# Half 0 of the first layer as a pipeline of recurrence units, with fewer early gate/up units

## What was changed

- `EARLY` goes from 11 to 9 gate/up units.
- The first four norm blocks are written out step by step, and the other four follow between pieces of the mixer.
- The units of half 0 come from `even`: the recurrence input of a unit is projected two units ahead, its convolution one unit ahead; the Sqrt activations come in pairs of units. Seven cycles (0 to 6) run beside norms 4 to 7 and outputs 0 to 3; the last pieces stand between the first of the early gate/up steps.
- The units of half 1 come from `even_beside`, at steps 20 to 56 of the gate/up sequence; half 1's norms at steps 5 to 20.
- Weights of the mixer come in 20 pieces of 128 columns instead of four of 256 and four of 384.
- One tap of the convolution with its bias is computed by ScalarE from PSUM; VectorE does the other three.
- The multiplication by the gain after a mixer or network no longer needs the reciprocal root; that goes into the residual addition.
- The gelu result has a scratch buffer of its own, and one Exp on one column stands at ScalarE's start.

```diff
-EARLY = 11
 SETUP_PARTS = 3
+EARLY = 9
+SHARED = 8
+MIXER = range(NTMP, NTMPALL)
+HIGH = range(NTMP + EARLY // 2, NTMPALL)
...
         self.banks_for_mixer_alone()
-        norms = self.blocks([("n", 0, 0, b) for b in range(NB)], lag=2, ahead=3, gain=(PRE_MIX, 0), parts=SETUP_PARTS)
-        for _ in range(NB // 2 + 2):
-            next(norms)
+        head = [self.item("n", 0, 0, b) for b in range(4)]
+        for it in head:
+            self.hload(it)
+            if it.b == 0:
+                self.set_gain(PRE_MIX, 0)
+            self.take_xt(it)
+        self.pre1(head[0])
+        self.pre2(head[0])
+        self.add("setup", part=0)
+        self.pre1(head[1])
         self.weights_from = len(self.steps)
-        self.room = range(NTMP, NTMPALL)
-        units = self.even_units(0, [(j, t) for t in range(2) for j in range(4)])
-        for i in range(4):
-            for piece in units.pop(0):
-                piece()
-                next(norms, None)
-            if i == 0:
-                self.add("constants")
-                self.set_gain(POST_MIX, 0)
-                self.set_gain(PRE_FFN, 0)
-                self.set_gain(POST_FFN, 0)
-
-        self.room = range(NTMPALL - 10, NTMPALL)
-        for piece in units.pop(0):
-            piece()
-        self.banks_for_mixer_and_outputs()
-        outs = self.blocks([("o", 0, 0, b) for b in range(4)])
-        pieces = [piece for unit in units for piece in unit]
-        pieces.pop(0)()
+        self.add("pause")
+        self.add("pause")
+        self.pre2(head[1])
+        self.turned(head[0])
+        self.pre1(head[2])
+        self.pre2(head[2])
+        self.add("pause")
+        self.add("pause")
+        self.pre1(head[3])
+        self.pre2(head[3])
+        self.turned(head[1])
+        self.turned(head[2])
+        self.turned(head[3])
+        self.add("setup", part=1)
+        self.add("setup", part=2)
+        self.weights_rest = len(self.steps)
+        self.add("wri")
+        late = self.blocks([("n", 0, 0, b) for b in range(4, NB)], lag=2, ahead=4)
+        outs = self.blocks([("o", 0, 0, b) for b in range(4)], lag=2, ahead=4)
+        rooms = [MIXER] * 4 + [HIGH] * 4
+        scans = [0, 0, 1, 1, 2, 0, 1, 1, 2]
+        norm_at = [5, 6, 7.5, 8.5, 9.5, 10.5, 11.5]
+        out_at = [28 + 2 * k for k in range(7)]
+        done = 0
+        cycle = 0
+        pieces = self.even(0, [(j, t) for t in range(2) for j in range(4)], rooms, scans)
+        for cost in pieces:
+            if cost is None:
+                cycle += 1
+                if cycle == 3:
+                    self.set_gain(POST_MIX, 0, ("ysc", self.n["ysc"]))
+                    self.set_gain(PRE_FFN, 0)
+                if cycle == 5:
+                    self.banks_for_mixer_and_outputs()
+                if cycle == 7:
+                    break
+                continue
+            done += cost
+            while norm_at and done >= norm_at[0]:
+                norm_at.pop(0)
+                next(late, None)
+            while out_at and done >= out_at[0]:
+                out_at.pop(0)
+                next(outs, None)
         for _ in outs:
-            pieces.pop(0)()
-            pieces.pop(0)()
+            pass
         self.banks_for_mixing()
-        self.add("mask")
-
-
         first = [(hc, 0) for hc in range(EARLY)]
         second = [(hc, 1) for hc in range(EARLY)]
         rest = [(hc, tile) for hc in range(EARLY, HC) for tile in range(2)]
         self.gated_units = {}
         n = 2 * EARLY
-        self.beside((0, 0), first, [(self.run(pieces), len(pieces), 0, n - 8)], stop=n - 8)
+        self.beside((0, 0), first, [((c for c in pieces if c is not None), 9, 0, SHARED)], stop=SHARED)
         self.banks_for_outputs()
-        outs = self.blocks([("o", 0, 0, b) for b in range(4, NB)], lag=3)
-        self.beside((0, 0), first, [(outs, 8, n - 8, n)], start=n - 8)
+        outs = self.blocks([("o", 0, 0, b) for b in range(4, NB)], lag=3, ahead=4)
+        self.beside((0, 0), first, [(outs, 8, SHARED, n)], start=SHARED)
         self.banks_for_mixing()
         self.room = range(NTMP)
-        norms = self.blocks([("n", 0, 1, b) for b in range(NB)])
-        pieces = [p for unit in self.even_units(1, [(j, t) for j in range(4) for t in range(2)]) for p in unit]
-        self.beside((0, 0), second + rest, [(norms, NB + 3, 0, 14), (self.run(pieces), len(pieces), 14, 48)], stop=48)
+        norms = self.blocks([("n", 0, 1, b) for b in range(NB)], lag=3, ahead=3)
+        self.beside((0, 0), second + rest, [(norms, NB + 4, 5, 20), (self.even_beside(1), 48, 20, 56)], stop=56)
         self.set_gain(PRE_MIX, 1)
-        left = self.beside_outputs((0, 0), second + rest, ("o", 0, 1), ("d", 0, 0), start=48)
+        self.set_gain(POST_FFN, 0)
+        self.add("constants")
+        self.add("mask")
+        left = self.beside_outputs((0, 0), second + rest, ("o", 0, 1), ("d", 0, 0), start=56)
         self.set_gain(POST_MIX, 1)
...
-    def even_units(self, half, order):
-
-        p = functools.partial
-        lru = [Step(half=half, j=j, t=t) for j, t in order]
-        sc = [Step(half=half, j=j, t=t) for j, t in order]
-        units = []
-        for i in range(len(order) + 1):
-            l, c = (lru[i], sc[i]) if i < len(order) else (None, None)
-            old = lru[i - 1] if i else None
-            pieces = []
-            if l:
-                opens = i == 0 or order[i][0] != order[i - 1][0]
-                pieces += [p(self.lru_head, l, opens), p(self.sc_cg, c, opens), p(self.sc_hs, c)]
+    def even(self, half, order, rooms, scans):
+
+
+
+        units = [Step(half=half, j=j, t=t, room=r) for (j, t), r in zip(order, rooms)]
+        self.ein = {}
+        n = len(units)
+        waiting = []
+        for i in range(n + 1):
+            yield None
+            cur = units[i] if i < n else None
+            nxt = units[i + 1] if i + 1 < n else None
+            after = units[i + 2] if i + 2 < n else None
+            if i == 0:
+                self.lru_xa(cur)
+                yield 1
+                self.lru_xa(nxt)
+                yield 1
+                self.sc_cg(cur)
+                yield 1
+                self.add("lru_conv", s=cur)
+                self.lru_xcb(cur)
+                self.sc_hs(cur)
+                yield 1
+            if cur:
+                self.lru_ri(cur)
+                yield 0.25
+                self.add("lru_gate", s=cur)
+            if nxt:
+                self.add("lru_conv", s=nxt)
+            if cur:
+                if i:
+                    self.sc_cg(cur)
+                    yield 1
+                self.lru_exp(cur)
+                self.add("lru_ix", s=cur)
+            if nxt:
+                self.lru_xcb(nxt)
+            if cur and i:
+                self.sc_hs(cur)
+                yield 1
+            for u in waiting[:scans[i]]:
+                self.lru_scan(u)
+                self.lru_out(u)
+                waiting.pop(0)
+                yield 0
+            if after:
+                self.lru_xa(after)
+                yield 1
+            if i % 2 and cur:
+                for u in units[i - 1:i + 1]:
+                    self.add("lru_sqrt", s=u)
+                    waiting.append(u)
+                for u in units[i - 1:i + 1]:
+                    self.lru_ga(u)
+                    yield 1
+            if cur:
+                self.sc_out(cur)
+                yield 1
+
+    def even_beside(self, half):
+
+        self.ein = {}
+        units = [Step(half=half, j=j, t=t, room=range(NTMP)) for j in range(4) for t in range(2)]
+        for i in range(len(units) + 1):
+            cur = units[i] if i < len(units) else None
+            old = units[i - 1] if i else None
+            if cur:
+                self.lru_xa(cur)
+                yield 1
             if old:
-                pieces.append(p(self.lru_tail, old))
-            if l:
-                pieces += [p(self.sc_out, c), p(self.lru_gates, l)]
+                self.add("lru_sqrt", s=old)
+                self.lru_ga(old)
+                yield 1
+            if cur:
+                self.add("lru_conv", s=cur)
             if old:
-                pieces.append(p(self.lru_ga, old))
-            if l:
-                pieces.append(p(self.add, "lru_gate", s=l))
-            if old:
-                pieces.append(p(self.lru_out, old))
-            units.append(pieces)
-        return units
+                self.lru_scan(old)
+                self.lru_out(old)
+            if cur:
+                self.sc_cg(cur)
+                yield 1
+                self.sc_hs(cur)
+                self.lru_xcb(cur)
+                yield 1
+                self.sc_out(cur)
+                yield 1
+                self.lru_ri(cur)
+                self.add("lru_gate", s=cur)
+                self.add("lru_ix", s=cur)
+                self.lru_exp(cur)
+                yield 1
 
...
-    def lru_head(self, s, opens):
-        if opens:
```

(169 more changed lines are left out.)

14 lines of the change are left out of this document (5 added, 9 removed).

## The program it belongs to

```python
hn = rms_norm(h, norm_mix_pre[0])
z = hn @ w_in                                   # 1024 -> 5 x 512
xa, ga, bg, cg, hs = split(z)
xa = causal_dwconv(xa, conv_w) + conv_b         # 4 taps
r, i = sigmoid(xa @ w_r + b_r), sigmoid(xa @ w_i + b_i)
log_a = -8 * r * softplus(-lam)
b = sqrt(-expm1(2 * log_a)) * (i * xa)
ya = linear_scan(exp(log_a), b) * gelu(ga)
yb = bg * causal_dwconv(cg * hs, sc_conv_w)     # 3 taps
m = concat(ya, yb) @ w_out
h = h + rms_norm(m, norm_mix_post[0])
f = (silu(hf @ w_gate) * (hf @ w_up)) @ w_down  # hf = rms_norm(h, ...), hidden 2816
h = h + rms_norm(f, norm_ffn_post[0])
```

## Baseline

| quantity | value |
|---|---|
| time, median of three executions | 1463.7 us |
| span of the profiled execution's slowest core (core 4) | 1464.6 us |
| spans of the eight cores | 1452.3 to 1464.6 us |
| TensorE busy | 1337.5 us (91%) |
| VectorE busy | 593.5 us (41%) |
| ScalarE busy | 510.0 us (35%) |
| GpSimd busy | 216.6 us (15%) |
| mean granted TensorE clock, core 4 | 0.966 |
| chain that ended last: share of PE, ACT, issue | 83%, 6%, 4% |

### Profiler output for the unedited kernel

How to read it: one execution, slowest core, us unless ns; L and a number is a source line. 1 busy time by engine, 2 the same in 40 slices (tenths; PEclk the granted TensorE clock), 3 DMA queues, 4 the chain that set the end, 5 groups by cost and what they waited for, 6 DMA issues and landing times.

```text
span 1464.6 us, 18714 instructions; the slowest of 8 cores (1452.3 to 1464.6 us)
## 1 busy us (share of the span) xinstructions
PE 1337.5 (91%) x6448; PEld 610.4 (42%) x6448; DVE 593.5 (41%) x826; ACT 510.0 (35%) x773; POOL 216.6 (15%) x492
## 2 busy tenths in 40 slices
PE   2887897888989999999999998999999999999996
PEld 1333343433434444444444444444444444444443
DVE  3665443455546333542336233532346222212122
ACT  4655554457765232322115133322124111111110
POOL 3102012100002211201103113001112002000000
PEclk9899898999999999999999999999999999999999
DMA  8999448733446822983447824963456536954032
GB/s 189 205 168 187 95 111 190 156 66 58 73 86 201 190 92 101 178 146 65 82 92 210 177 88 118 175 110 58 87 128 187 134 113 144 173 101 85 1 115 87
DMA packets 50924, 183.88 MB, mean 126 GB/s; under 512 B 5904, under 2 KB 6032, under 8 KB 50576
## 3 DMA queue, kind: packets, MB, share of 16 engines
q0 software_dynamic: 28368, 102.38, 42.6%
q1 hardware_dynamic: 22320, 80.26, 16.3%
q10 hardware_dynamic: 144, 0.05, 0.0%
HBM read 251.48 MB, written 33.55 MB: 195 GB/s over the span
## 4 chain that ended last, share of the span: by engine, by line
PE 83%; ACT 6%; issue 4%; DMA 3%; DVE 3%; POOL 1%; ACTq 0%; SPq 0%; POOLq 0%; DVEq 0%
PE psum L787 39%; PE psum L852 21%; PE psum L796 11%; PE psum L840 7%; DMA WORK<-x 2%; PE psum L820 2%; PE psum L862 2%; ACT L926 1%; DVE WORKB L1039 1%; DMA wring<-w_sc 1%; DVE psum L1025 1%; DVE WORK L1029 1%; POOL STAT L1188 1%; ACT WORKB L910 0%; PE psum L804 0%
## 5 line engine op out<-in xcount | busy, mean ns | idle before, releaser
L787 PE MATMUL psum<-XN,wring 128*128 128x512 bf16 x2816 | 650.5, 386 | 27.0 <-DVE A L1045 14.6
L787 PEld LDWEIGHTS psum<-XN,wring 128*128 128x128 bf16 x2816 | 277.5, 99 | 365.5 <-issue 53.2
L852 PE MATMUL psum<-wring,A 128*128 128x512 bf16 x1408 | 307.3, 379 | 1.0 <-DVE A L1045 1.0
L1045 DVE TENSOR_TENSOR A<-A,psum 128x512 bf16<-128x512 bf16 x176 | 120.7, 686 | 323.7 <-PE psum L787 323.6
L900 ACT ACTIVATE A<-psum 128x512 bf16<-128x512 f32 x176 | 105.0, 597 | 390.9 <-PE psum L787 390.7
L796 PE MATMUL psum<-XN,wring 128*128 128x512 bf16 x896 | 222.9, 400 | 9.4 <-DMA wring<-w_sc 5.0
L852 PEld LDWEIGHTS psum<-wring,A 128*128 128x128 bf16 x1408 | 137.0, 98 | 163.4 <-issue 1.5
L1025 DVE SCALAR_TENSOR_TENSOR psum<-psum,STAT,GAIN 128x1024 f32<-128x1024 f32 x64 | 82.7, 1293 | 297.4 <-POOL STAT L1188 297.4
L881 ACT ACTIVATE WORKB<-psum 128x1024 bf16<-128x1024 f32 x64 | 65.5, 1024 | 344.0 <-PE psum L852 255.0
L796 PEld LDWEIGHTS psum<-XN,wring 128*128 128x128 bf16 x896 | 89.8, 102 | 122.5 <-issue 30.6
L840 PE MATMUL psum<-wring,Y 128*128 128x512 bf16 x512 | 117.8, 384 | 6.0 <-DVE WORK L1029 5.9
(11 more groups left out here) (113 smaller groups left out, 607.3 us busy)
## 6 DMA issues: line engine op xcount, KB each, us to landing
wring<-w_gu POOLq DMA_DIRECT2D x88, 512.0 KB, 13.9
hbuf<-WORK SPq DMA_DIRECT2D x48, 512.0 KB, 3.0
WORK<-hbuf SPq DMA_DIRECT2D x48, 512.0 KB, 4.2
wring<-w_dn POOLq DMA_DIRECT2D x44, 512.0 KB, 6.2
WORK<-x SPq DMA_DIRECT2D x32, 512.0 KB, 7.1
wring<-w_outs POOLq DMA_DIRECT2D x20, 512.0 KB, 5.1
wring<-w_sc POOLq DMA_DIRECT2D x12, 768.0 KB, 17.1
out<-WORK SPq DMA_DIRECT2D x16, 512.0 KB, 2.9
```

What stands on the lines that cost most here:

```text
L787: ins = e.matmul(ps(s.bank), lhsT=W[:, c, s.up * P:(s.up + 1) * P], rhs=XN[s.half][:, c, toks(s.tile)], start=(c == 0), stop=(c == KC - 1))
L852: ins = e.matmul(ps(it.pair + q), lhsT=A[:, c, blk(it.b)], rhs=W[:, c % 2, q * NT:(q + 1) * NT], start=(c == 0), stop=(c == HC - 1))
L1045: e.tensor_tensor(out=a, in0=a, in1=ps(s.bank), op=ALU.mult).then_inc(sems["up"], 1)
```

## A guess before measuring

TensorE, busy 91% of the span, was taken to set the end. Terms of 12, 3, 4 and 6 us made 25 us; less 8 us, 17 us were left: 1446 us, range 1430 to 1462 us.

## Measured

Change in run time: -5.4%.

The kernel after takes 1386.5 us (median of four, 1385.6 to 1387.5 us) against 1463.6 us; the ratio is 0.9461 with a 95% interval of 0.9415 to 0.9506. It is 77 us faster. The profiled execution has a span of 1385.0 us on its slowest core (core 3).

The account below looks back on a forecast made before the run.

Parts of the forecast that it names:

- The budget ended at 260 us: Windows up to 260 us: TensorE idles 73.6 us there, 18 us of it start-up; the reachable loss was summed from these.
- The forecast of 17 us: Whole kernel: gains of 25 us, less 8 us for DMA share and fewer early units, leave 17 us.
- The unit at about 11 us, 12 us in all: First tile's recurrence units: about 11 us each instead of 13.9, 3 us on each of four, 12 us.
- 3 us for the first projection: Start of the kernel: smaller weight pieces bring the first projection, put at 36 us, some 3 us forward.
- The 18 us of start-up "that every order has": Start of the kernel: 18 of TensorE's 73.6 us idle up to 260 us are start-up under any order.
- the unit and the outputs together: Recurrence units 12 us; projections between outputs 0 to 3 fill part of their waits, 4 us.
- ScalarE becomes the next limit: Recurrence units: ScalarE gains one 0.7 us pass per unit and loses half its Sqrt table loads (1.28 us each).
- "6 us" for half 1's norms: 240 to 260 us: norms start five slots into early gate/up, matmuls cover x's 18.34 us load; 6 of 8.7 us idle.
- The 8 us taken off for DMA and for fewer early units: DMA share 1.02 at 60 to 80 us, and nine early units hide less of outputs 4 to 7: 8 us off.
- "the same bytes": 60 to 80 us, DMA share 1.02: a shorter mixer needs the same bytes sooner; part of the 8 us off.
- The strongest way to the other side: Full DMA engines deliver no earlier; scratch buffers and table swaps hold half 1's mixer back: 1469 us; slower had 0.09.

## Looking back

### Why the prediction had the direction right and the size wrong

**The main cause.** The kernel became 77 us faster mainly because the work of the recurrence units (one group of 128 channels in one tile of 512 positions) was put in another order. A core takes its positions in two halves, half 0 and half 1. Before, a short bf16 copy that TensorE waits for stood directly behind the older unit's two Exp and its Sqrt in ScalarE's in-order queue. Now the Exp follow the unit's own gates, and in half 1 the Sqrt follows the next unit's first projection, so that this chain is done early: one copy of half 1 ends at 299.41 us, and the gate matmul that needs it starts at 302.35 us. In half 0 a unit's projection also begins two units ahead and its convolution one unit ahead. TensorE's waits for the copy were 19.4 us in half 0 and 17.1 us in half 1 before and are 0.6 us in both after, and the stretches at half clock behind them are gone too.

For half 1 this is isolated: in the kernel before, with the copy moved ahead of the older unit's Exp and Sqrt, and those and the scan moved behind the short convolution, the same 593 matmuls took 127.7 us instead of 153.7, and the kernel 1441.0 us. With half 1's old order put back into the kernel after, 31 of the 77 us were gone. In half 0 the same two moves gained only 2.5 us up to the first gate/up projection, of 23.5 us that the whole change gained there. What carries half 0 is the work begun ahead: without it the kernel after took 28 us more, and with the Sqrt unit by unit instead of in pairs 11 us more. With half 0's old order put back whole it took 46 us more; that is more than the change had gained there, so it shows how much the new plan depends on its order, and not what the order gave.

The Trainium skill, page "TensorE: Matmul & The Clock Gate", section "Architectural detail: the array is 16× 32×32, not 1× 128×128", says that ScalarE and VectorE take their work strictly first in, first out. By that rule, a copy that is issued behind a Sqrt does not start before it, and the trace agrees: in the kernel before the input of one copy is ready at 320.42 us, and the copy starts at 324.71 us, with the end of the Sqrt ahead of it (324.81 us in the records).

**The budget ended at 260 us (the step that failed most).** The prediction said that the loss within reach lay ahead of 600 us, but it summed TensorE's idle time only up to 260 us and gave no term to half 1's units (281 to 435 us), though the diff rewrites them too. There TensorE stood 17.1 us and lost 8.9 us more at lower clock; after the change it lost 0.0 us of 132.9. The forecast of 17 us was made of 19 us in half 0 with its start and 6 us in half 1's norms, less 8 us for the DMA engines and the fewer early units. The profiled cores show 29.4 us and 12.7 us for the first two, no cost for the third, and 25.9 us in half 1's units, which had no term. Another 5.6 us in the last gate/up of half 0 and 4.2 us behind TensorE's last matmul had none either.

**Waits were priced without the clock.** Summed over the records at the lower of its two levels (granted 0.5, 1.2 GHz), TensorE of the profiled core spent 75 us of the first 500 at half clock before and 17 us after; the records begin at 31.6 and 26.6 us. The Trainium skill, page "TensorE: Matmul & The Clock Gate", section "What's actually happening", lists two states, an idle one of 1.2 GHz and a busy one of 2.4 GHz. The records of both kernels agree, as they hold only 0.5 and 1.0. Up to the end of half 0's last gate/up work (505 and 431 us) TensorE's idle time fell by 49 us (from 99 to 50), and what the half clock cost on top by 25 us. In half 1's units alone seven waits of 1.3 to 3.0 us cost half as much again: 26.0 us for 17.1 us of idle time.

**"The unit at about 11 us, 12 us in all" and "3 us for the first projection".** The direction of both terms was right, and both were too small. The unit was put at 11 us instead of 13.9, 12 us over four units, and the smaller weight pieces were to bring the first projection forward from 36 us. The 36 us was a misreading: the first projection of the kernel before ran from 26.7 to 30.3 us, and 36.14 us is where the second began, behind its weights. The first now ends at 24.3 us, 6.0 us earlier. The 18 us of start-up "that every order has" fell too: TensorE's idle time in the first 20 us went from 18.0 to 16.0 us. Ahead of the outputs the gate matmuls of four units in a row come 9 us apart (55.18 to 82.33 us) where they had come 13 us apart (56.37 to 96.28 us). From the first projection to the first gate/up 23.5 us were saved, where the unit and the outputs together had been given 16.

That ScalarE becomes the next limit fits two figures: it is 90% busy from 40 to 80 us, and doing the Sqrt unit by unit cost 11 us. Projecting each unit in its own turn cost 28 us.

**"6 us" for half 1's norms.** The prediction expected this from starting half 1's norms five slots into the gate/up units. The term held for what it named: with these norms begun at once in the kernel after, it took 6.5 us more. The stretch as a whole saved 12.7 us; what the other half comes from was not tried.

**The 8 us taken off for DMA and for fewer early units.** They did not come. From 60 to 80 us the DMA share is 1.04 and TensorE is busy 18.64 of 20 us at full clock. With nine early units the stretch of outputs 4 to 7 lost 6.5 us, against 6.2 with eleven. And "the same bytes" was a misreading: before, half 0's order took each channel group's weights anew for the second tile (12 loads of 512 KB and 12 of 768 KB in all), after there are 40 of 256 KB, so 15 MB became 10. The 5% that the software queue moves less (102.38 to 97.14 MB) is not the main cause: with the new loads and half 0's old order the way from the first projection to the first of half 1 took 261.5 us, against 250.6 with the old loads and 216.5 in the kernel after.

**The strongest way to the other side** was that full DMA engines and ScalarE's table swaps would hold the mixer back in half 1 too, and end at 1469 us. ScalarE has more work in half 1's units after (104.7 against 96.5 us) and holds nobody, since its long chain is done before the copy is due.

### What to carry to other kernels

On an in-order engine, order the work by who waits for it: a short copy that TensorE needs must not stand directly behind a long chain that it doesn't need yet. It can go ahead of the chain, or the chain can be issued earlier in pieces, as here. This has to be done on every queue of the chain at once, since moving the copy on ScalarE alone gave 5 us in one half and cost 6 us in both. A small repeated wait of TensorE is worth more than its own time, and it is worth looking for over the whole span that a diff touches; here each microsecond of wait in half 1 carried half a microsecond of half clock with it. In half 0, where the units follow each other with little between, the order within a unit was not enough (2.5 us), and work started one or two units ahead was needed (28 us).

### What the runs showed of the hardware

A switch of ScalarE's tables costs no more here than its record: an activation ended at 319.88 us, the load took 319.90 to 321.18 us, and the Exp began at 321.20 us. A whole switch is thus 1.3 us. Some 35 of them (13 for Silu, 8 for Exp, 7 each for Sqrt and gelu) stand in half 1's units before and after alike, in each the next activation begins within 0.02 us of the load's end, and after the change TensorE waits for none of them.

In half 1's units of the kernel before, five of TensorE's seven waits for the copy lasted 2.7 to 3.0 us, and within 1 us of the end of each the granted clock fell from 1.0 to 0.5 (from 304.6, 325.1, 345.6, 386.5 and 407.0 us on). With the other two, of 1.3 and 1.4 us, it did not fall.

One profile, that of the kernel before with the copy and the short convolution moved ahead, holds a third value of the granted clock, 0.81. All four cores of one die show it for 15.1 us, each beginning between 425 and 427 us, and two cores of the other die for 4.4 us. On the slowest core TensorE never stopped from 420 to 457 us, and got 71 matmuls through in these 15.1 us, against 84 in the 15.2 us behind them.

From 60 to 80 us of the kernel after a DMA share of 1.04 did not keep TensorE from being 93% busy (18.64 of 20 us).
